# x in 256-column pieces, small loads between chunks, last rows added and stored by block, and transposes of the identity before the first x

## The edit

x is loaded in eight pieces of 256 columns, each with its own semaphore. Each piece is turned into one half of `tp` and split by itself ("half turn"), one ahead of each chunk. The load of the first norm's gains stays at the front of ScalarE's queue; ScalarE then runs a two-column Copy, and its other small loads are issued between the chunks. TensorE transposes the identity 12 times before the first piece, and 8 times after each of the first two. In the last chunk of the last tile the matmuls are ordered by row block, the two row blocks are added apart, and each is stored by SyncE. The counts of `staged` and `turned` are shifted, as x no longer uses them.

```diff
+            def load_x(h):
+                s = slice(h * KC_CHUNK * P, (h + 1) * KC_CHUNK * P)
+                sp.dma_start(xres[:, :, s], x[0, :, s].rearrange("(b p) n -> p b n", p=P)) \
+                    .then_inc(x_landed[h], 16)
+
+            x_before = {0: (0,), 1: (1,), 2: (2,), 3: (3,), 4: (4, 5), 5: (6,), 6: (7,)}
             for j in range(2 * CH):
-                if j < DT:
-                    sp.dma_start(xres[:, :, j * N:(j + 1) * N],
-                                 x[0, :, j * N:(j + 1) * N].rearrange("(b p) n -> p b n", p=P)) \
-                        .then_inc(x_landed[j], 16)
+                for h in x_before.get(j, ()):
+                    load_x(h)
                 load(gla_w_in[0], j % CH * KC_CHUNK * P, j // CH * N, Lin(C["gla_in"]), j)
...
+            for b in range(TB):
+                sp.wait_ge(staged, G["ffn1"] + FT + DT + b)
+                sp.dma_start(out[0, b * P:(b + 1) * P, (DT - 1) * N:DT * N], stage[:, b, :]).then_inc(last_stored, 16)
+            sp.wait_ge(last_stored, 16 * TB)
...
+                    order = [(r, b) for r in range(KC_CHUNK) for b in range(TB)]
+                    if rows_first and j == chunks - 1:
+                        order = [(r, b) for b in range(TB) for r in range(KC_CHUNK)]
...
+            def half_turn(h):
+
+                if h >= 2:
+                    pe.wait_ge(half_hi, h - 1)
+                    pe.wait_ge(half_lo, h - 1)
+                pe.wait_ge(x_landed[h], 16)
+                for kk in range(KC_CHUNK):
+                    for b in range(TB):
+                        k = KC_CHUNK * h + kk
+                        last = pe.transpose(tp[:, 2 * (h % 2) + kk, b * P:(b + 1) * P],
+                                            xres[:, b, k * P:(k + 1) * P], ident[:, :])
+                last.then_inc(half_turned, 1)
+
+            def warm_up(count):
+
+                for _ in range(count):
+                    pe.transpose(wk[:, 1, 0:P], ident[:, :], ident[:, :])
 
             pe.wait_ge(ident_made, 1)
-            turn(Lin(0))
+            warm_up(12)
             pe.wait_ge(mix_rows_landed, 16)
             pe.transpose(wk[:, 0, 0:GAIN_FFN0], grow[0:GAIN_FFN0, :], ident[0:GAIN_FFN0, 0:GAIN_FFN0]) \
                 .then_inc(rows_turned, 1)
-            turn(Lin(1))
+            half_turn(0)
+            warm_up(8)
+            half_turn(1)
+            warm_up(8)
...
-                if j in (2, 4):
-                    turn(Lin(j // 2 + 1))
-                if j % 2 == 0:
-                    pe.wait_ge(tp_hi, j // 2 + 1)
-                    pe.wait_ge(tp_lo, j // 2 + 1)
+                if 1 <= j < CH - 1:
+                    half_turn(j + 1)
+                pe.wait_ge(half_hi, j + 1)
+                pe.wait_ge(half_lo, j + 1)
...
+            load_rows(*rows[0])
+            ac.wait_ge(consts_made, 1)
+            nc.scalar.activation(act[:, 0, 0:2], nhalf[:, 0:2], ACT.Copy)
+
+            def small_loads(j):
+
+                if j == 0:
+                    load_rows(*rows[1])
+                    load_rows(*rows[2])
+                elif j == 1:
+                    load_rows(*rows[3])
+                    load_rows(*rows[4])
+                    load_rows(*rows[5])
+                elif j == 2:
+                    load_narrow(wn, gla_w_in[0][:, 2 * KD + 2 * D:2 * KD + 2 * D + R], 0)
+                elif j == 3:
+                    ac.dma_start(w_g2[:, :], gla_w_g2[0]).then_inc(small_landed, 16)
+                    ac.dma_start(b_f[:, :], fox_b_f.rearrange("a h -> h a")).then_inc(small_landed, 16)
...
                     for j in range(CH):
-                        if j in FIRST_TURNS:
-                            n = FIRST_TURNS.index(j)
-                            turn_x(n, GAIN_MIX0, n)
+                        half_x(j)
                         if j == CH - 1:
                             narrow_split(wn, wn_hi, 0)
                         hi(c0, j)
+                        small_loads(j)
...
-            last_x(DT - 1)
+
+            last = slice((DT - 1) * N, DT * N)
+            for b in range(TB):
+                if b == 0:
+                    ve.wait_ge(rows_summed, 1)
+                    ve.wait_ge(out_stored, 16 * (DT - 1))
+                else:
+                    ve.wait_ge(chunk_used, C["down1"] + DT * HCH)
+                nc.vector.tensor_tensor(stage[:, b, :], acc[:, (DT - 1) % 2, b, :], xres[:, b, last],
+                                        ALU.add).then_inc(staged, 1)
```

More of the change, by code:

```diff
@@ L107, in build @@
     g = 0
-    for name, tiles in (("x", DT), ("gla_qk", 2 * QT), ("gla_y", GH), ("gla_o", DT), ("ffn0", FT),
+    for name, tiles in (("gla_qk", 2 * QT), ("gla_y", GH), ("gla_o", DT), ("ffn0", FT),
                         ("down0", DT), ("fox_qk", 2 * DT), ("fox_y", DT), ("fox_o", DT), ("ffn1", FT)):
@@ L207, in build @@
         hi_done, lo_done, chunk_used = sem("hi_done"), sem("lo_done"), sem("chunk_used")
-        x_landed = [sem(f"x_landed_{t}") for t in range(DT)]
+        x_landed = [sem(f"x_landed_{h}") for h in range(CH)]
+        half_turned, half_hi, half_lo = sem("x_half_turned"), sem("x_half_hi"), sem("x_half_lo")
+        rows_summed, last_stored = sem("last_rows_summed"), sem("last_rows_stored")
         mix_rows_landed, rows_landed, small_landed = sem("norm_mix_landed"), sem("rows_landed"), sem("small_landed")
@@ L244, in build @@
         ROW_LOADS = 5
-        FIRST_TURNS = (0, 1, 4, 6)
         @block.sync
@@ L297, in turn, with tile @@
                 wait(pe, tp_lo, n)
[L298 to L303, removed]
+                wait(pe, staged, n + 1)
                 for kk in range(N // P):
                     for b in range(TB):
-                        last = pe.transpose(tp[:, kk, b * P:(b + 1) * P], src[:, b, kk * P:(kk + 1) * P],
+                        last = pe.transpose(tp[:, kk, b * P:(b + 1) * P], stage[:, b, kk * P:(kk + 1) * P],
                                             ident[:, :])
                 last.then_inc(turned, 1)
-            def tile(pair, c, off, hi, lo, chunks=CH, turn_n=None, mid=None, before=None, ready=None):
+            def tile(pair, c, off, hi, lo, chunks=CH, turn_n=None, mid=None, before=None, ready=None,
+                     rows_first=False):
                 for j in range(chunks):
@@ L328, in tile @@
                     wait(pe, lo_done, c + (off + j + 1))
-                    for r in range(KC_CHUNK):
+                    order = [(r, b) for r in range(KC_CHUNK) for b in range(TB)]
+                    if rows_first and j == chunks - 1:
+                        order = [(r, b) for b in range(TB) for r in range(KC_CHUNK)]
+                    for r, b in order:
                         k = j * KC_CHUNK + r
@@ L332, in tile @@
                         wl = w_lo[:, slot, r * N:(r + 1) * N]
[L333 to L338, removed]
+                        o = acc[:, pair, b, :]
+                        xh, xl = hi[:, k, b * P:(b + 1) * P], lo[:, k, b * P:(b + 1) * P]
+                        pe.matmul(o, xh, wh, start=(k == 0), stop=False)
+                        pe.matmul(o, xh, wl, start=False, stop=False)
+                        last = pe.matmul(o, xl, wh, start=False, stop=(k == chunks * KC_CHUNK - 1))
+                        if rows_first and j == chunks - 1 and (r, b) == (KC_CHUNK - 1, 0):
+                            last.then_inc(rows_summed, 1)
                     last.then_inc(chunk_used, 1)
@@ L379, in out_and_ffn @@
                          turn_n=Lin(g_down - 1 + t) if t and g_down is not None else None,
-                         ready=g_up + FT if t == 0 else None)
+                         ready=g_up + FT if t == 0 else None, rows_first=g_down is None and t == DT - 1)
+            def half_turn(h):
[12 more added lines that the diff above has]
+                    pe.transpose(wk[:, 1, 0:P], ident[:, :], ident[:, :])
             pe.wait_ge(ident_made, 1)
-            turn(Lin(0))
+            warm_up(12)
             pe.wait_ge(mix_rows_landed, 16)
@@ L464, in _ @@
                 tile(t % 2, Lin(C["gla_in"]), t * CH, xt_hi, xt_lo,
-                     turn_n=Lin(DT - 1 + t) if 1 <= t <= 2 * QT else None, mid=jobs.get((t, 1)),
+                     turn_n=Lin(t - 1) if 1 <= t <= 2 * QT else None, mid=jobs.get((t, 1)),
                      before=first_turns if t == 0 else None)
@@ L510, in pv @@
                 else:
-                    pe.wait_ge(staged, G["fox_y"] + g - DT)
+                    pe.wait_ge(staged, G["fox_y"] + g)
                 for hh in range(4):
@@ L585, in squares @@
                 if n is not None:
-                    ac.wait_ge(staged, n + 1 - DT)
+                    ac.wait_ge(staged, n + 1)
                 elif t:
@@ L647, in silu @@
                     wait(ac, chunk_used, used)
-                    wait(ac, staged, Lin(g_up - DT, 1, i) if i is not None else Lin(g_up - DT))
+                    wait(ac, staged, Lin(g_up, 1, i) if i is not None else Lin(g_up))
```

(33 more changed lines are left out.)

## The computation

```python
def reference(x, ...):
    for i in range(2):
        h = rms_norm(x, norm_mix[i])
        x = x + (gla_mixer(h, ...) if i == 0 else fox_mixer(h, ...))
        h = rms_norm(x, norm_ffn[i])
        x = x + (silu(h @ w_gate[i]) * (h @ w_up[i])) @ w_down[i]
    return x
# gla_mixer: proj = h @ w_in (2048 x 6160); the last 16 columns of it feed the gate
```

## Where the time went without the edit

| | |
|---|---|
| time, median of 3 executions | 2366.73 us (2366.46 to 2367.95) |
| span of the profiled execution, first to last instruction | 2364.5 us |
| TensorE matmul busy | 2343.2 us (99%) |
| VectorE, ScalarE, GpSimd busy | 59%, 45%, 7% |
| chain that ended last, TensorE's share | 98% |
| `w_lo` of one chunk, VectorE, mean | 1.27 us |
| `w_hi` of one chunk, ScalarE, mean | 1.06 us |
| load of `gla_wn`, 128 KB, from issue to landing | 11.7 us |
| four first loads of x, 512 KB each, from issue to landing, median | 7.8 us |

### Its profile

The page is one execution under the profiler, slowest core; times in us unless marked ns, Lnnn a source line. Parts: engine busy times, 40 slices in busy tenths (PEclk is TensorE's granted clock), DMA queues, the critical chain, the costliest instruction groups (busy, mean ns, idle before and its releaser), DMA issues.

```text
span 2364.5 us, 30185 instructions
## 1 busy us (share of the span) xinstructions
PE 2343.2 (99%) x10706; PEld 1946.4 (82%) x10706; DVE 1405.2 (59%) x1562; ACT 1071.0 (45%) x1242; POOL 158.8 (7%) x188
## 2 busy tenths in 40 slices
PE   8999999999999999999999999999999999999999
PEld 6788878888888888888888888888888888888887
DVE  4668555566666676444465555555666666665443
ACT  5444554544444444444444456445444444444332
POOL 2224210000000000000011110001000000000000
PEclk9999999999999999999999999999999999999999
DMA  6455456566666665555667665655666666656664
GB/s 205 137 169 161 142 156 192 187 194 195 190 193 191 197 191 192 192 190 189 181 181 194 173 211 152 169 175 184 193 194 192 193 192 193 192 192 203 203 199 137
DMA packets 228196, 435.57 MB, mean 184 GB/s; under 512 B 17444, under 2 KB 17544, under 8 KB 227992
## 3 DMA queue, kind: packets, MB, share of 16 engines
q1 hardware_dynamic: 223040, 429.97, 58.9%
q0 software_dynamic: 752, 4.21, 0.5%
q10 hardware_dynamic: 4328, 0.37, 0.1%
HBM read 432.38 MB, written 2.11 MB: 184 GB/s over the span
## 4 chain that ended last, share of the span: by engine, by line
PE 98%; DVE 1%; ACT 0%; DMA 0%; issue 0%; POOL 0%; DVEq 0%; ACTq 0%
PE acc L336 31%; PE acc L338 31%; PE acc L337 31%; PE tp L306 1%; PE wk L438 1%; DVE w_lo L894 1%; PE wk L490 0%; PE tp L500 0%; DMA xres<-in_x_dram 0%; PE wk L412 0%; PE wk L349 0%; PE wk L350 0%; PE wk L348 0%; PE wk L516 0%; PE wk L517 0%; PE wk L518 0%
## 5 line engine op out<-in xcount | busy, mean ns | idle before, releaser
L894 DVE TENSOR_TENSOR w_lo<-raw,w_hi 128x1024 fp32r<-128x1024 f32 x816 | 1026.8, 1268 | 756.9 <-ACT w_hi L554 756.7
L554 ACT ACTIVATE w_hi<-raw 128x1024 fp32r<-128x1024 f32 x816 | 861.2, 1060 | 1033.6 <-PE acc L338 992.8
L336 PE MATMUL acc<-w_hi,xt_hi 128*128 128x512 f32 x2304 | 904.8, 393 | 5.5 <-DVE w_lo L894 3.9
L338 PE MATMUL acc<-w_hi,xt_lo 128*128 128x512 f32 x2304 | 898.6, 390 | 0.0
L337 PE MATMUL acc<-w_lo,xt_hi 128*128 128x512 f32 x2304 | 898.2, 390 | 0.0
L336 PEld LDWEIGHTS acc<-w_hi,xt_hi 128*128 128x128 f32 x2304 | 433.3, 188 | 97.9 <-DVE w_lo L894 5.0
L338 PEld LDWEIGHTS acc<-w_hi,xt_lo 128*128 128x128 f32 x2304 | 433.1, 188 | 90.4
L337 PEld LDWEIGHTS acc<-w_lo,xt_hi 128*128 128x128 f32 x2304 | 433.4, 188 | 89.5 <-issue 1.0
L336 PE MATMUL acc<-w_hi,ht_hi 128*128 128x512 f32 x704 | 274.4, 390 | 0.0
L338 PE MATMUL acc<-w_hi,ht_lo 128*128 128x512 f32 x704 | 274.1, 389 | 0.0
L337 PE MATMUL acc<-w_lo,ht_hi 128*128 128x512 f32 x704 | 274.1, 389 | 0.0
(11 more groups left out here) (174 smaller groups left out, 906.0 us busy)
## 6 DMA issues: line engine op xcount, KB each, us to landing
raw<-in_ffn_w_gate_dram SPq DMA_DIRECT2D x176, 512.0 KB, 4.4
raw<-in_ffn_w_up_dram SPq DMA_DIRECT2D x176, 512.0 KB, 4.3
raw<-in_ffn_w_down_dram SPq DMA_DIRECT2D x176, 512.0 KB, 4.3
raw<-in_fox_w_in_dram SPq DMA_DIRECT2D x128, 512.0 KB, 5.1
raw<-in_gla_w_in_dram SPq DMA_DIRECT2D x96, 512.0 KB, 4.1
raw<-in_gla_w_o_dram SPq DMA_DIRECT2D x32, 512.0 KB, 4.4
raw<-in_fox_w_o_dram SPq DMA_DIRECT2D x32, 512.0 KB, 4.2
xres<-in_x_dram SPq DMA_DIRECT2D x4, 512.0 KB, 7.8
```

The lines of the kernel that those rows point to most:

```text
L336: pe.matmul(o, xh, wh, start=(k == 0), stop=False)
L338: last = pe.matmul(o, xl, wh, start=False, stop=(k == chunks * KC_CHUNK - 1))
L554: nc.scalar.activation(w_hi[:, slot, :], raw[:, slot, :], ACT.Copy).then_inc(hi_done, 1)
L894: nc.vector.tensor_tensor(w_lo[:, slot, :], raw[:, slot, :], w_hi[:, slot, :].bitcast(F32), ALU.subtract).then_inc(lo_done, 1)
```

## On the chip

About level: a run takes 0.25% less time than it did.

| | before | changed |
|---|---|---|
| median of 7 executions | 2366.73 us | 2361.1 us |
| range | 2366.28 to 2369.31 us | 2360.24 to 2363.62 us |
| profiled execution: time, span | span 2364.5 us | 2363.62 us, span 2361.8 us |
| ratio | | 0.9975, 95% interval 0.9966 to 0.9984 |

The kernel became 5.6 us faster, 0.25%. The profile was taken in the slowest of the seven executions of the changed kernel. Its span is only 2.7 us shorter than that of the kernel before, and that has to be explained too.

The account below looks back on a forecast made before the run. The prediction took TensorE, busy for 99% of the span, to bound the kernel. It summed 2366.7 us less 4.3 us at the start and 1.4 us at the end to 2361.0 us, range 2358.6 to 2364.0 us.

Parts of the forecast that it names:

- three causes at the start: Before the first matmul: first piece of x with half the bytes, 1.28 us table load already over, matmuls at full rate.
- The term of the start: From kernel start to second tile: 5.2 us gained, about 0.9 us given back later, so the start brings 4.3 us.
- 5.2 us of gain: Up to the unbroken TensorE stream: first matmul near 9.1 us at full rate, against a start costing about 14.3 us.
- small stalls: First chunks: half turn and split take 3.3 us per chunk on ScalarE and VectorE against 3.2 us on TensorE.
- what is given back: Ninth chunk, released at 41.16 us by squares and `rstd`, moves up only some 4.3 us; about 0.9 us lost.
- The term of the end: After the last matmul: last half add takes 0.6 us and SyncE issues a half-size store, 1.4 us less.
- the change acts only at the two ends: Whole kernel: TensorE is busy for 99% of the span, and the change acts only where it isn't.
- The feared way to a slower kernel: `gla_wn` load, needed near 29 us, lands as late as 38 us; 9 us wait, time 2370 us; chance of slower 0.04.

## Review

### Why the prediction was right, and where its terms were not

The prediction of 2361.0 us came out against 2361.1 us. That TensorE's stream begins and ends sooner was right, and so were its three causes at the start. That the sum is met to 0.1 us is luck: two of its terms were off by half a microsecond each, in opposite ways, and one effect of several microseconds was not in it.

**The main cause of the 5.6 us.** TensorE, busy for 99% of the kernel, begins its unbroken stream sooner, and the kernel stops sooner after it. The first matmul of the second tile came at 41.80 us instead of 45.56 us, 3.8 us sooner. The stretch from the end of the last matmul to the end of the span was 3.7 us instead of 5.6 us. With the old end put back alone, the kernel took 2363.5 us, and the stretch was 5.6 us again. All else between the two ends is the same work.

**How the start is composed.** The prediction ascribed it to a smaller first load, a table load taken out of the way, and transposes and matmuls at the full rate. Each of the three carried weight:

- With the transposes of the identity left out, the first matmul came at the same 8.99 us, but the first chunk ran at 0.43 us a matmul instead of 0.23; the second tile came 2.7 us later and the time was 2363.4 us.
- With the small loads first and the table load back on the chain, the second tile came 1.3 us later, and the time was 2362.6 us.
- With pieces of 512 columns, the other parts and the old end, the time was 2365.0 us, 1.5 us above the same with pieces of 256 columns; the second tile came 1.4 us later.

The three sum to 5.4 us, over the 3.8 us that they bring together. The traces suggest why, though no run tests it. In the old order only five matmuls of the first chunk were slow, and TensorE stood for 0.79 us behind that chunk anyway, for VectorE. In the new order without the transposes all twelve were slow, and nothing hid them.

**The term of the start, 4.3 us, was too large by 0.5 us.** Its beginning was nearly exact: first matmul forecast near 9.1 us, measured 8.99 us. Two slips in it partly cancel. The 5.2 us of gain set the new 9.1 us against an old 14.3 us from which two turns had been taken off. The two half turns that TensorE has done by 9 us (0.9 us) weren't taken off, so the gain up to there is 6.2 us. The step that failed is the one that allowed only "small stalls", priced at nothing, for the eight chunks and 0.9 us in all for what is given back: 2.4 us were given back. The first seven chunks started 3.34 us apart on the mean (8.99 to 29.04 us), in turn about 3.2 and 3.5 us, where a chunk and a half turn are 3.16 us of work: 1.1 us. In the longer steps TensorE started 0.14 us after the end of VectorE's `w_lo`. The eighth chunk waited 0.60 us for its `w_lo`; on VectorE the split of the narrow weights (0.53 us) stands between the last piece of x and that chunk. The second tile waited 0.48 us, where the kernel before had no wait. With half of the norm's squares left out, that last wait was gone and the second tile came 0.5 us sooner, so it was the chain of the norm's factor. Each first matmul after such a wait also took 0.47 or 0.50 us instead of 0.40 us.

**The term of the end, 1.4 us, was too small by 0.5 us.** The add went from 1.23 to 0.69 us. The way from the end of the add to the end of the span went from 4.3 us (2360.19 to 2364.5 us) to 2.9 us (2358.85 to 2361.8 us). The store of half the size, issued by SyncE, landed 2.5 us after its issue; the whole one, issued by GpSimd, 3.0 us after. Of the 1.4 us forecast 0.6 us was the add, so the store was given 0.8 us; it brought 1.4 us. Whether the size, the issuing engine or the split into two did it was not parted.

**What the prediction left out: a loss in the middle.** It said that the change acts only at the two ends. In the profiled execution of the changed kernel 2.9 of the 5.7 us were lost again at 116.5 to 122.4 us. There three GpSimd operations of the gate, 5.5 us each, slow VectorE's `w_lo` (the low part of a chunk of weights) from 1.3 to 4.45 us. TensorE runs out of chunks and waits 2.5 us for `w_lo`, then 3.1 us for `gla_kT`, which VectorE makes behind them. In that second wait its granted clock fell to 0.50 (1.2 of 2.4 GHz), and about 14 matmuls after it ran 0.43 instead of 0.23 us apart. With those three operations cut to 16 of 256 columns, `w_lo` took 1.29 us, the clock stayed at 1.00, the time was 2353.6 us, and four executions lay within 0.05 us. This is not a price of the change as such, for the kernel before pays it too. Of its 31 executions beside the experiments 20 lay at 2366.2 to 2366.7 us and 11 up to 2370.1 us; the six slowest, from 2369.1 us on, have a mean granted clock of 0.998, all others 0.999. In its profiled execution the clock fell over the matmuls between the two waits, which only shortened the second one, and cost nothing. The change moves the start of this stretch by 3.7 us (VectorE's `w_lo` slows at 97.97 instead of 101.67 us). Whether that makes a costly meeting likelier wasn't shown: the 7 executions of the changed kernel lie between 2360.2 and 2363.6 us, too few to tell. The fastest of each, 2366.28 and 2360.24 us, are 6.0 us apart; 0.4 us of that is more than the two ends explain and was not traced.

The Trainium skill, in "TensorE: Matmul & The Clock Gate", Part 1, says that the lower level is the default and that activity releases it, that the point where it changes differs from run to run, and that matmuls of 512 columns are 426.7 ns apart there. The trace agrees: 0.43 us apart at a granted 0.50, and a cost that differs between executions of one kernel.

The Trainium skill, in "SBUF — State Buffer", section "Who interferes with whom", says that a VectorE instruction with two SBUF inputs contends with a GpSimd instruction that reads SBUF. The trace agrees: `w_lo` has two, and took 4.45 us beside such operations of 5.5 us and 1.29 us with them cut to 1.4 us and less.

**The feared way to a slower kernel** was that the `gla_wn` load, issued at 12.5 instead of 4.5 us, lands too late. It didn't: the load took 6.7 us instead of 11.7 us, landed near 19 us, and was needed at 29.8 us.

### What to carry to other kernels

Where one engine is busy for 99% of the time, what is left lies in its first and last microseconds. Read the chain up to the first matmul and from the last one, and check the forecast at a mark behind everything that changed (here the first matmul of the second tile), which shows tenths of a microsecond that the total hides. If TensorE must wait for its first operand anyway, let it transpose something that is already there: 28 small transposes were worth 2.3 us here. And when executions of one kernel differ by microseconds, look for the waits beside which TensorE's clock falls: taking them away brought 7.5 us and runs that agree to 0.05 us, more than the whole change at both ends. That kernel leaves out most of three operations of the gate, so the 7.5 us are what the stretch costs, and a kernel that does the whole work would first have to move them elsewhere.

### What the runs showed of the hardware

- The granted clock of the first 10 us is shown as 1.00 in all of these profiles, and without the transposes of the identity also that of the stretch from 9 to 13 us, although the matmuls in it were 0.43 us apart. At the start of a kernel the distance between matmuls tells the rate, and the clock's row does not.
- A fall of the clock costs from nothing to 2.9 us, by where it lies against the waits: slow matmuls ahead of a wait only shorten the wait (from 3.13 to 1.54 us with the old end), while over full work about 14 matmuls 0.43 instead of 0.23 us apart cost 2.9 us.
- GpSimd operations of 5.5 us made VectorE's splits 3.5 times as long (4.45 against 1.29 us), and through them held up TensorE for 0.6, 2.5 and 3.1 us, though it has no operand in common with them.
